# Writing out the loops of four engines in a two-layer encoder step: the plain feed-forward third and the second attention

## The edit

Seven loops are replaced by Python `for` loops of the same range, so that each round's instructions stand in the program one after the other: three in the plain feed-forward third (each used by both layers), four in the second attention. The rounds m = 0 to 4, which were written out before, join the same range. SyncE's loops stay. The diff, whole:

```diff
@@ gpsimd, second attention @@
-            with pool.Fori(0, 3) as j:
+            for j in range(3):
                 for par in range(2):
                     pair_c(j * 2 + par, par, False)
@@ tensor, plain feed-forward third @@
-                for m in range(5):
-                    pair_up(m)
-                with pe.Fori(5, NFF // 2) as m:
+                for m in range(NFF // 2):
                     pair_up(m)
@@ tensor, second attention @@
-            with pe.Fori(0, 3) as j:
+            for j in range(3):
                 for par in range(2):
                     pair(j * 2 + par, par, False)
@@ scalar, plain feed-forward third @@
-                for m in range(5):
-                    pair_up(m, False)
-                with act.Fori(5, NFF // 2 - 1) as m:
+                for m in range(NFF // 2 - 1):
                     pair_up(m, False)
@@ scalar, second attention @@
-            with act.Fori(0, 3) as j:
+            for j in range(3):
                 for par in range(2):
                     pair(j * 2 + par, par, False)
@@ vector, plain feed-forward third @@
-                for m in range(5):
-                    pair_up(m, False)
-                with dve.Fori(5, NFF // 2 - 1) as m:
+                for m in range(NFF // 2 - 1):
                     pair_up(m, False)
@@ vector, second attention @@
-            with dve.Fori(0, 3) as j:
+            for j in range(3):
                 for par in range(2):
                     pair(j * 2 + par, j, par, False)
```

## What the kernel has to compute

```python
def mixer_c(h, j, W, cache):
    q, k, v = jnp.split(h @ W['w_in_c'][j], 3, axis=-1)
    ...
    out = band_attention_prompt(q, k, v, NPREV_C, bias_fn, None)
    ...
    return out @ W['w_out_c'][j], (new_k, new_v)

def swiglu(h, i, W):
    return (jax.nn.silu(h @ W['w_ffn_gate'][i]) * (h @ W['w_ffn_up'][i])) @ W['w_ffn_down'][i]

def trunk(x, c, caches, W):
    for i in range(DEPTH):
        ...
        x = x + gt1 * rmsnorm(y, g[1])
        h = rmsnorm(x, g[2]) * (1 + sc2) + sh2
        x = x + gt2 * rmsnorm(swiglu(h, i, W), g[3])
```

## Baseline

| | |
|---|---|
| median of 3 runs | 2831.5 us (2829.8 to 2832.38) |
| the profiled execution | 2827.7 us |
| its span, first to last instruction | 2825.9 us |
| TensorE busy | 2701.1 us, 96% of the span |
| TensorE weight loads busy | 2511.6 us, 89% |
| VectorE busy | 1585.6 us, 56% |
| ScalarE busy | 1226.8 us, 43% |
| GpSimd busy | 77.5 us, 3% |
| mean granted TensorE clock | 0.980 |

### One profiled run, no edit

One profiled execution on the slowest core, in us unless ns is written; L12 is line 12 of the kernel. 1 busy time (PEld: TensorE's weight loads), 2 busy tenths in 40 slices (PEclk: granted clock), 3 DMA queues, 4 the chain that ended last, 5 costly groups with the idle time before them and its releaser, 6 DMA issues.

```text
span 2825.9 us, 46181 instructions
## 1 busy us (share of the span) xinstructions
PE 2701.1 (96%) x17882; PEld 2511.6 (89%) x17882; DVE 1585.6 (56%) x2677; ACT 1226.8 (43%) x2172; POOL 77.5 (3%) x130
## 2 busy tenths in 40 slices
PE   6898999999999999999989999999999999999998
PEld 4656999898999999999978787888989999999997
DVE  4365545536546957567634343444465468575774
ACT  5454433336534423224644454545565344323243
POOL 0000000000000000000010000000000000000000
PEclk9999999999999999999999999999999999999999
DMA  9477111134444422223321111111344443322232
GB/s 335 138 274 269 31 40 32 50 105 132 133 138 131 122 77 82 75 75 111 114 85 48 49 48 49 55 48 31 114 136 127 133 135 103 95 75 77 74 98 97
DMA packets 382525, 292.60 MB, mean 104 GB/s; under 512 B 27852, under 2 KB 362628, under 8 KB 375796
## 3 DMA queue, kind: packets, MB, share of 16 engines
q1 hardware_dynamic: 370180, 236.18, 27.5%
q0 software_dynamic: 12144, 53.62, 5.4%
HBM read 262.88 MB, written 32.09 MB: 104 GB/s over the span
## 4 chain that ended last, share of the span: by engine, by line
PE 85%; ACT 6%; DVE 4%; issue 2%; DMA 1%; ACTq 1%; DVEq 1%; SPq 0%; POOL 0%
PE psum L979 8%; PE psum L981 7%; PE psum L980 7%; PE psum L1442 7%; PE psum L1443 7%; PE psum L1444 7%; PE psum L1541 4%; PE psum L1542 4%; PE psum L1543 4%; PE psum L989 3%; PE psum L991 3%; PE psum L990 3%; PE psum L1154 3%; PE psum L1172 3%; PE psum L1142 3%; PE psum L1611 2%
## 5 line engine op out<-in xcount | busy, mean ns | idle before, releaser
L979 PE MATMUL psum<-h_hi,w_hi 128*128 128x352 f32 x1104 | 380.0, 344 | 15.5 <-DVE h_lo L2507 7.1
L981 PE MATMUL psum<-h_hi,w_lo 128*128 128x352 f32 x1104 | 362.0, 328 | 0.0
L980 PE MATMUL psum<-h_lo,w_hi 128*128 128x352 f32 x1104 | 361.7, 328 | 0.0
L1442 PE MATMUL psum<-h_hi,w_hi 128*128 128x352 f32 x1056 | 341.7, 324 | 1.2 <-DVE w_lo L2927 1.2
L1443 PE MATMUL psum<-h_lo,w_hi 128*128 128x352 f32 x1056 | 338.8, 321 | 0.0
L1444 PE MATMUL psum<-h_hi,w_lo 128*128 128x352 f32 x1056 | 338.6, 321 | 0.0
L979 PEld LDWEIGHTS psum<-h_hi,w_hi 128*128 128x128 f32 x1104 | 213.8, 194 | 27.9 <-issue 15.9
L1541 PE MATMUL psum<-fp_hi,d_hi 128*128 128x352 f32 x704 | 227.5, 323 | 0.0
L3122 DVE TENSOR_TENSOR f_lo<-f_raw,f_hi 128x1024 fp32r<-128x1024 f32 (+1 forms) x128 | 152.2, 1191 | 133.0 <-ACT f_hi L2245 133.0
L1542 PE MATMUL psum<-fp_lo,d_hi 128*128 128x352 f32 x704 | 226.6, 322 | 0.0
L1543 PE MATMUL psum<-fp_hi,d_lo 128*128 128x352 f32 x704 | 226.4, 322 | 0.0
(11 more groups left out here) (436 smaller groups left out, 5733.7 us busy)
## 6 DMA issues: line engine op xcount, KB each, us to landing
ada_m<-in_w_ada SPq DMA_DIRECT2D x20, 2048.0 KB, 7.7
w_raw<-in_w_ffn_gate SPq DMA_DIRECT2D x88, 256.0 KB, 3.3
w_raw<-in_w_ffn_up SPq DMA_DIRECT2D x88, 256.0 KB, 3.3
d_raw<-in_w_ffn_down SPq DMA_DIRECT2D x72, 256.0 KB, 3.3
f_raw<-in_w_ffn_gate SPq DMA_DIRECT2D x80, 192.0 KB, 2.7
f_raw<-in_w_ffn_up SPq DMA_DIRECT2D x80, 192.0 KB, 2.7
f_raw<-in_w_ffn_down SPq DMA_DIRECT2D x64, 192.0 KB, 2.6
f_raw<-in_w_ffn_down SPq DMA_DIRECT2D x80, 128.0 KB, 2.6
```

The lines of the kernel that those rows point to most:

```text
L979: nc.tensor.matmul(out, wh[:, k], hi[:, k, c], start=(k == 0), stop=False)
L980: nc.tensor.matmul(out, wh[:, k], lo[:, k, c], start=False, stop=False)
L981: last = nc.tensor.matmul(out, wl[:, k], hi[:, k, c], start=False, stop=(k == kt - 1))
L1442: nc.tensor.matmul(out, w_hi4[i][:, part, k], hi[:, k], start=k == 0, stop=False)
```

## Measured

Faster: a run takes 0.51% less time than it did.

| | before | changed |
|---|---|---|
| median of 6 runs each, us | 2831.68 (2826.19 to 2835.57) | 2816.63 (2812.42 to 2822.18) |
| profiled execution, us | 2827.7 (span 2825.9) | 2812.95 (span 2811.2) |
| attention, pairs 0 to 6, us | 481.12 | 468.16 |

The ratio is 0.9949 with a 95% interval of 0.9933 to 0.9965: 14 us less by the ratio and 15 by the medians, with 10 to 19 as bounds. The forecast was 13.1 less, at 2818.4. It was right in sign and size, and 2816.63 lies in its range. The runs of either kernel spread over 9 to 10 us, two thirds of the gain, so what follows goes by stretches of a trace more than by whole times.

The account below looks back on a forecast made before the run. TensorE, busy 96% of the span, was taken as the bound, losing time at the attention's loops. Stalls 6.5, slow clock 4.1 and register work 2.5 sum to 13.1 us: 2831.5 - 13.1 = 2818.4 us, range 2812.7 to 2825.0.

Parts of the forecast that it names:

- Stalls: TensorE's two attention back edges, ending pairs 1 and 3: waits for refetching the loop's head go, 6.5 us gained.
- register work: Register instructions inside the six looped attention pairs go: 0.42 us a pair, 2.5 us gained.
- The slow clock: Pairs 2 and 4 start at a reduced TensorE clock behind the back edges; all of it gained, 4.1 us.
- Pair 0: First attention pair keeps the rest of its 70.83 us, with its `w_lo` wait; another 4.1 us only as range end.
- The table load: ScalarE's exponential table load moves within the first pair to ahead of the first exponential; cost 0 to 1.28, taken as 0.
- The third rival: At the attention pairs' boundary another wait is hidden; half of each stall stays, 5.8 us gained, 2825.7 us; chance 0.09.
- The copy of `k_out`: ScalarE's copy in the attention pairs remains TensorE's next wait, 1.0 us in each looped pair.
- The feed-forward loops: Writing out the plain feed-forward rounds in each layer gains 0, since TensorE has no idle time there.
- Late pages: Written-out feed-forward code is fetched late, 5.8 us a page; all 8 late give 2864.8 us; chance 0.04.
- first rival: The wait at the attention's back edges belongs to something that stays; only 2.5 us gained, 2829.0 us; chance 0.07.
- The rest of the program: Everything outside the attention was to stay the same within 2 us.

Follow-up runs that it names:

- the hint: Kernel before with loops kept; TensorE's and ScalarE's attention loops got an instruction at each round's head naming the closing branch ahead; 2822.8 us, ratio 0.997.
- a body of 600: Changed kernel, but TensorE's last six rounds of each plain feed-forward third became two loop rounds of three old rounds each; 2817.29 us, ratio 0.9946.
- the feed-forward change alone: Kernel before with only the plain feed-forward third's loops written out on TensorE, ScalarE and VectorE; 2827.0 us, ratio 0.9988.
- the attention alone: Kernel before with only the second attention's four loops written out (TensorE, ScalarE, VectorE, GpSimd); 2817.44 us, ratio 0.9944.

## Looking back

### Why the prediction was right, step by step

*Stalls, 6.5 us, and register work, 2.5.* Pairs 1 and 3 went from 69.93 and 69.96 to 66.27 and 66.30: 3.66 each, forecast 3.24 or 3.27 and 0.42. The fetch behind the stall, inferred from 3 packets, is shown: by the branch's own record and the packet that moves within it, by the length of the body, and by the hint. Of the 3 packets only that one falls within the stall; the other two moved behind it. The attention now moves 29 packets instead of 35. Its 7701 recorded instructions of TensorE have become 7337, some 253 to a packet, so 1.4 of the 6 packets went with the register instructions, and an estimate from these numbers is that each of the two branches back had some 2 packets moved in addition.

*The slow clock, 4.1 us.* Pairs 2 and 4 went from 69.35 and 68.09 to 66.32 and 66.31: 3.03 and 1.78 less, of which 0.42 each is register work; 2.61 and 1.36 stay for the clock, forecast 2.66 and 1.40. It went with the stalls, in every kernel that had no wait of 3 us there.

*Pair 0* went from 70.83 to 70.33, forecast 70.4, with its wait for `w_lo` (2.4 us). The table load, now in front of the first exponential, cost nothing there: the exponential starts 2.05 us behind the start of the copy of `k_out`, and 2.01 before.

*Where a step was incomplete.* The prediction put the whole stall on TensorE's back edges and said of ScalarE only that its table load goes. The runs show that ScalarE's back edge, with the table load behind it, was late by as much and lay hidden beside TensorE's. Because the change takes both away at once, the sum was right; for TensorE's loop alone it would have been wrong by 10 us. The prediction did not see this, so here it was lucky. The third rival, another late thing at the boundary, was right that there was one, though it was ScalarE's own branch and not its copy of `v_tok`; it fell only because the change removes that one too.

*The copy of `k_out`* was named as TensorE's next wait, 1.0 us a pair. 0.9 us is still idle there, in all seven pairs, but the profile now names no releaser for it, where in the earlier trace rows it named ScalarE's copy.

*The feed-forward loops, 0.* Their stretches were full before and are full after, and their branches take 0.2 us beside products already issued. Late pages, the slower rival, did not come: 8 more packets and no idle. The *first rival*, a stall that is not the branch's, is ruled out by the change itself, with which the stall went, and by the hint.

*The rest of the program* was to stay within 2 us. In the profiled pair of executions it did not quite: 14.7 us less span, of which 12.96 lies in the attention. The attention began 1.06 later, and some 3 us came out behind it, 2.5 of them in layer 1's feed-forward block; the last section says what differs there. By the medians the gain is 15.05 us, 2.1 more than the attention's, and for that part the sum had no term: that the forecast lies so near is the attention's 12.96 against 13.1, and the rest is chance as far as is known. The six weight tiles that the prediction gives to a pair are three (ScalarE makes three `w_hi` in pair 5); nothing hangs on it.

The Trainium skill (Runtime: NRT & Kernel Launch, Instruction fetch mechanics) gives TensorE room for 2048 instructions and says that a taken branch beyond the fetched pages waits for a transfer; the runs agree, with 0.24 us for a body of 600 and 3.3 to 3.7 us for bodies of some 2200 and 2300; nothing between was run. The window of two pages, of 256 instructions each, that the same section gives for such a branch does not fit: the body of 600 is longer and did not wait. The price of 108 ns for a compare-and-branch (Advanced Engine Details and Errata, Control Flow Timing) is by these runs between that of TensorE's branch not taken (76 to 88 ns) and its cheapest taken one (207 ns).

### What to carry to other kernels

Look at a loop's own branch records and at the first wait behind each taken branch, on every engine that feeds the critical one: an idle time that no semaphore ended, once per round, was here the target being fetched again, and two engines can hide the same loss behind each other. A short body (here 200 to 600 instructions) cost nothing to keep as a loop; a long one is written out, or its branch is hinted ahead, or long products are put in front of the branch to cover it. Count the clock with the stall: here 4.0 of 13 us came from the slow products behind it.

### What the runs showed of the hardware that was not expected

TensorE's branch record contains the fetch (3.6 us) and ScalarE's doesn't: its taken branch at 1582.41 in the trace of before is 45 ns long, and its next instruction stands 2.7 us later.

The same products in the feed-forward third do not always follow each other at the same distance. From start to start they stand 158.9, 160.0 or 161.1 ns apart, steadily for many rounds, at clock 1.00 with TensorE fully busy. Windows of 84 us in layer 0 and layer 1 count it; first before, then the changed kernel, then the one with SyncE's loops written out:

```profile
750.00:834.00 84.00, 84.00 (x531) 84.00 (x530) 38.36 (x44) 31.37 (x44) 0.00 (x0) 1.00 0.47 136
2152.00:2236.00 84.00, 84.00 (x523) 84.00 (x522) 41.40 (x47) 32.15 (x45) 0.00 (x0) 1.00 0.46 134
```

```profile
2152.00:2236.00 84.00, 84.00 (x531) 84.00 (x530) 38.45 (x45) 31.69 (x45) 0.00 (x0) 1.00 0.47 137
```

```profile
2152.00:2236.00 84.00, 84.00 (x523) 84.00 (x523) 37.84 (x44) 31.67 (x44) 0.00 (x0) 1.00 0.46 134
```

Layer 1 has 523 products in the window in one and 531 in another, 1.5% apart, and two kernels with every loop of TensorE's written out stand on either side. The second trace of the changed kernel had 160.0 where the first had 158.9. Of the five traces whose feed-forward loops are written out, three show 158.9 in layer 1, one 160.0 and one 161.1; with the loops kept both ends occur too. So the loops do not decide it. Between the same two products of layer 1 (those that start at 2152.08 and 2340.11 us in the trace of before) lay 188.0 us before and 185.5 in the changed kernel and in the one that kept TensorE's attention loop: the distance is worth some 2.5 us of a span, from execution to execution. Over a longer stretch (2023.6 to 2448.9 us in the trace of before) it was 425.3 us before and 420.2 in the kernel that kept TensorE's attention loop; the other 2.6 us came from waits ahead of the shorter stretch and behind it.

The 3 to 6 us by which that kernel and the feed-forward change alone came out below before, with the attention as it was, are therefore only in part of this size, and their cause is not shown: the spans of their traces, 2825.0 and 2826.8, lie beside before's 2825.9. Against the written-out feed-forward rounds as the cause stands that the changed kernel gains 2.1 us beyond the attention's part by the medians, and the attention alone, with those loops kept, 1.8. What sets the distance, and whether written-out rounds meet the short one more often, was not tried and stays open.
